# A decoder layer on eight cores: group norm's root as a power on GpSimd, width-two pooling from one subtraction, and preparation work of the first FFN placed elsewhere

### Which function is being tuned?

```python
D_MODEL, BATCH, SEQ, D_FF = 1024, 16, 2048, 2816      # f32 inputs and output
mod = silu(c) @ ada_w + ada_b                          # nine vectors: sh, sc, g for three blocks
x = x + g1 * (0.5 * swiglu(modulate(rms_norm(x), sh1, sc1), ffn1_w13, ffn1_w2))
h = modulate(rms_norm(x), sh2, sc2)
q, k, v, g, u, a_r, a_p = split(h @ w_in)              # 1024 1024 2048 2048 1024 1024 1024
ret = head_group_norm(retention_chunkwise(rope(q), rope(k) / 16, v)) * ret_gn_w   # 4 heads, chunks of 128
y_r = (silu(g) * ret) @ w_ret_branch
y_p = (causal_multiscale_pool(u) @ pool_lin * pool_scale) @ w_pool_branch         # windows 2, 4, 8, 16
x = x + g2 * ((sigmoid(a_r) * y_r + sigmoid(a_p) * y_p) @ w_out)
x = x + g3 * (0.5 * swiglu(modulate(rms_norm(x), sh3, sc3), ffn2_w13, ffn2_w2))
out = rms_norm(x)

def head_group_norm(y, w):        # over the 512 values of a head
    yc = y - mean(y); return yc * rsqrt(mean(yc * yc) + 1e-6) * w

def pool_of_group(u, window):     # trailing mean, the count excludes padding, minus the token
    return (cumsum(u) - lagged(cumsum(u), window)) / minimum(position + 1, window) - u
```

### What does the change do?

The root of the group norm leaves VectorE: GpSimd computes it with a power of -0.5, in four instructions a chunk, after the pooling of the next channel group and before the decayed queries. The pooling group of width two is one subtraction of neighbours, with the half moved into pool_scale. In FFN1 the first pair converts its last w13 block and first three w2 blocks earlier, x1's stores of that pair are issued in the second pair, the fold of pool_lin moves from the third pair to the second and the scaling of W_r from the second to the third, and fewer of GpSimd's weight-casting DMAs are issued beside the second and third pairs, more beside the fourth.

```diff
@@ -203,6 +203,7 @@
     yn = small((4,), F32)
     zn = small((4,), F32)
     nb4 = small((4,), F32)
+    mhalf = small((4,), F32)
     t16 = small((2, 16), F32)
     mask = cst[:, C_MASK:C_MASK + 512]
...
@@ -361,13 +362,9 @@
             load_staged(e, j)
             if j and STAGED[j - 1][0] != "ada":
                 store_cast(STAGED[j - 1])
-            if u[0] == "f13" or u[0] == "f2" and u[3] < 6:
+            if u[0] == "f13" or u[0] == "f2" and u[3] not in (1, 2):
                 x_chunks(2)
-            if u[0] == "f2":
-                x1_stores(e, 0, u[3] - 2)
         store_cast(("f2", 0, 0, 7))
-        x1_stores(e, 0, 6)
-        x1_stores(e, 0, 7)
 
         def load_weights(n):
             use = USES[n]
@@ -413,14 +410,17 @@
                     for _ in range({0: 2, 5: 1, 7: 1}.get(k, 0) if l == 0 else 0):
                         load_staged(e, si[0])
                         si[0] += 1
-                    if (l, p, k) == (0, 2, 10):
-                        for w in B.need("sp", ("ada_used", 12)):
+                    if (l, p, k) == (0, 1, 10):
+                        for w in B.need("sp", ("ada_used", 8)):
                             e.wait_ge(*w)
                         e.dma_start(out=sb(PREP[0], (8, 256), F32), in_=lin_d).then_inc(*B.inc("adak0", "linl", by=16))
                     if l == 1 and p and k in (3, 4):
                         out_stores(e, 2 * p - 5 + k)
-                    if 3 + 2 * l <= k < 7 + 2 * l:
-                        load_residual(e, l, p, k - 3 - 2 * l)
+                    if (l, p) == (0, 1) and k < 4:
+                        x1_stores(e, 0, 2 * k)
+                        x1_stores(e, 0, 2 * k + 1)
+                    if 5 <= k < 9:
+                        load_residual(e, l, p, k - 5)
                 for ds in range(8):
                     weights_for(n)
                     n += 1
...
@@ -449,13 +449,13 @@
             free = [("ada_used", prev[1])]
         else:
             free = [("cast_a", prev), ("cast_b", prev)]
+        if u == ("ada", 10):
+            free += [("pst", 1)]
         if u == ("ada", 14):
-            free += [("pst", 1)]
-        if u == ("ada", 10):
             free += [("wr", 6), ("wr", 7)]
+        if u == ("ada", 15):
+            free += [("rst", 6), ("rst", 7)]
         if u == ("ada", 11):
-            free += [("rst", 6), ("rst", 7)]
-        if u == ("ada", 15):
             free += [("fold", 1, 7)]
         for w in B.need("sp", *free):
             e.wait_ge(*w)
...
@@ -495,7 +495,7 @@
 
     def prep_transfers(e, p, ds):
 
-        if p == 1:
+        if p == 2:
             for k in ((ds - 3,) if 2 < ds < 7 else (4, 5, 6, 7) if ds == 7 else ()):
                 for w in B.need("sp", ("wr", k)):
...
                             ).then_inc(*B.inc(f"adak{k % 2}", "wrl", k, by=16))
-        if p == 2 and ds > 5:
+        if p == 1 and ds > 5:
             nh = ds - 6
...
@@ -608,20 +608,20 @@
                 if l == 0 and p > 0:
                     for w in B.need("pool", ("used", ("f13", 0, p, 0))):
                         e.wait_ge(*w)
-                    cast_dma(3)
+                    cast_dma(2)
                 for i, t in enumerate(nxt):
                     sums(e, ph, t)
                     if l == 0 and p > 0:
-                        cast_dma(2)
+                        cast_dma((0, 1, 1, 5)[p])
                 if l == 0 and p > 0:
                     for w in B.need("pool", ("used", ("f13", 0, p, 8))):
                         e.wait_ge(*w)
-                    cast_dma(1)
-                if l == 0 and p == 2:
+                    cast_dma((0, 1, 0, 1)[p])
+                if l == 0 and p == 1:
                     scale_lin(e)
                 for ds in range(4 * len(nxt)):
                     products(e, ph, nxt[ds // 4], (2 * (ds % 4), 2 * (ds % 4) + 1))
-                    if l == 0 and p == 1 and ds > 1:
+                    if l == 0 and p == 2 and ds > 1:
                         for k in ((ds - 2,) if ds < 6 else (2 * ds - 8, 2 * ds - 7)):
                             scale_w_ret(e, k)
             if l == 0:
...
@@ -694,7 +694,7 @@
 
     def scale_w_ret(e, k):
 
-        for w in B.need("pool", ("wrl", k), ("rst", k - 2) if k > 1 else ("ada_used", 9)):
+        for w in B.need("pool", ("wrl", k), ("rst", k - 2) if k > 1 else ("ada_used", 13)):
             e.wait_ge(*w)
...
@@ -702,11 +702,13 @@
                         op=ALU.mult).then_inc(*B.inc("pool_prep", "wr", k))
 
     def scale_lin(e):
-        for w in B.need("pool", ("ada_used", 13)):
+        for w in B.need("pool", ("ada_used", 9)):
             e.wait_ge(*w)
         e.dma_start(out=sb(PREP[1], (8, 1024), BF16), in_=wp_d.rearrange("a p f -> p a f")).then_inc(
             *B.inc("wplsem", "wpl", by=16))
-        for w in B.need("pool", ("linl",)):
+        e.tensor_scalar(out=vecs[:, V_PS:V_PS + 2], in0=vecs[:, V_PS:V_PS + 2], scalar1=0.5, scalar2=None,
+                        op0=ALU.mult).then_inc(*B.inc("pool_prep", "ps"))
+        for w in B.need("pool", ("linl",), ("ps",)):
             e.wait_ge(*w)
         e.tensor_tensor(out=sb(PREP[0] + 12, (8, 256), BF16), in0=sb(PREP[0], (8, 256), F32),
                         in1=vecs[:, V_PS:V_PS + 8].unsqueeze(2).broadcast_to([128, 8, 256]),
...
@@ -744,6 +746,22 @@
                             in1=qdec.unsqueeze(2).broadcast_to([128, 4, 2, 128]), op=ALU.mult).then_inc(
                 *B.inc("pool_qd", "qd", t, c))
 
+        def root(t, c):
+
+            for w in B.need("pool", ("bn", t, c, 3), ("on", t, c - 1, 3) if c else (("on", t - 1, 3, 3) if t else None),
+                            ("setup",)):
+                e.wait_ge(*w)
+            e.tensor_scalar(out=ve, in0=mv[:, :, 1], scalar1=EPS, scalar2=None, op0=ALU.add).then_inc(
+                *B.inc("pool_nr", "ve", t, c))
+            e.tensor_scalar(out=zn, in0=mv[:, :, 0], scalar1=-1.0, scalar2=None, op0=ALU.mult).then_inc(
+                *B.inc("pool_nr", "zn", t, c))
+            for w in B.need("pool", ("ve", t, c)):
+                e.wait_ge(*w)
+            e.tensor_tensor(out=yn, in0=ve, in1=mhalf, op=ALU.pow).then_inc(*B.inc("pool_nr", "yn", t, c))
+            for w in B.need("pool", ("zn", t, c), ("yn", t, c)):
+                e.wait_ge(*w)
+            e.tensor_tensor(out=nb4, in0=zn, in1=yn, op=ALU.mult).then_inc(*B.inc("pool_nr", "nb4", t, c))
+
         def pool_group(t, g):
 
             U = Ub[g % 2]
...
+                for w in B.need("pool", ("yo", t - 1, 7) if t else ("x1st", 6), ("x1st", 7) if t == 0 else None):
+                    e.wait_ge(*w)
+                e.tensor_tensor(out=pooledT[:, 0:2, :], in0=U[:, :, 15:527], in1=U[:, :, 16:528],
+                                op=ALU.subtract).then_inc(*B.inc("pool_pooled", "pl", t, 0))
+                B.same(("pooled", t, 0), ("pl", t, 0))
+                if first:
+                    for w in B.need("pool", ("pl", t, 0)):
+                        e.wait_ge(*w)
+                    e.memset(pooledT[:, 0:2, 0:1], 0.0).then_inc(*B.inc("pool_pooled", "p16", t, 0))
+                    B.same(("pooled", t, 0), ("p16", t, 0))
+                return
             cur, lag, k = U, 1, 0
             while lag < POOLW[g]:
                 dst = ptmp[k % 2]
...
@@ -805,6 +836,8 @@
             for c in range(4):
                 if c < 3:
                     pool_group(t, c + 1)
+                root(t, c)
+                if c < 3:
                     make_qd(t, c + 1)
                 cast_dma(1)
             for u in ([(1, t + 1)] if t + 1 < NTILES else [(2, 0)]):
...
@@ -948,7 +981,7 @@
             e.wait_ge(*w)
         e.matmul(q[:, :], lhsT=onesb, rhs=sumf[t % 2], start=True, stop=True).then_inc(*B.inc("pe_norm", "msf", t))
 
-    FOLDS = ((), (), (), (0, 1, 2), (3, 4, 5), (6, 7), (8, 9, 10, 11), (12, 13, 14, 15))
+    FOLDS = ((), (), (), (), (0, 1, 2, 3), (4, 5, 6, 7), (8, 9, 10, 11), (12, 13, 14, 15))
 
     def fold(e, take, group, ds):
...
@@ -1190,7 +1223,7 @@
         for k in range(11):
             for t in tiles:
                 if (l, p, t) == (0, 0, 1):
-                    act_cast(e, USES[k + 1])
+                    act_cast(e, USES[k + 1 + k // 9])
                 for sl in range(2):
                     s = 2 * k + sl
                     i = 4 * k + 2 * (t % 2) + sl
@@ -1200,13 +1233,15 @@
                         e.wait_ge(*w)
                     e.activation(out=sa[i % 4], in_=bank("ab", l, t, s, 0)[:, :], func=AF.Silu).then_inc(
                         *B.inc("act_silu", "sa", l, t, s))
+            if (l, p) == (0, 0) and k in (8, 10):
+                act_cast(e, USES[k + 2 + k // 10])
             if l == 1 and p > 0 and k < 2:
                 act_sqrt_f(e, 2 * p - 2 + k)
         nxt = [2 * p + 2, 2 * p + 3] if p + 1 < NPAIRS else ([0] if l == 0 else [])
         ph = (0 if l == 0 else 2) if p + 1 < NPAIRS else 1
         for ds in range(8):
-            if (l, p) == (0, 0) and ds < 7:
```

(55 more changed lines are left out.)

### What does the profiler show before the change?

One profiled execution on the slowest core, in us unless ns is written; L12 is line 12 of the kernel. 1 busy time (PEld: TensorE's weight loads), 2 busy tenths in 40 slices (PEclk: granted clock), 3 DMA queues, 4 the chain that ended last, 5 costly groups with the idle time before them and its releaser, 6 DMA issues.

```text
span 3949.4 us, 51301 instructions; the slowest of 8 cores (3908.7 to 3949.4 us)
## 1 busy us (share of the span) xinstructions
PE 3600.2 (91%) x17120; PEld 1629.9 (41%) x17120; DVE 1528.6 (39%) x2467; ACT 1080.0 (27%) x1618; POOL 1419.5 (36%) x1094
## 2 busy tenths in 40 slices
PE   5977997789899898989989898998989999999997
PEld 1433443334444443444444344444434444444443
DVE  2431551634533526354342635435262132322313
ACT  2222111112103324141432414143241142332312
POOL 4211333222025445463544445354553125141300
PEclk8988999899999999999999899999999999999998
DMA  6857998988855666646466262543635435353331
GB/s 215 244 194 235 225 232 209 246 200 217 207 157 166 160 219 129 223 131 205 153 171 208 97 217 105 195 152 134 226 107 174 142 131 191 114 179 126 120 129 65
DMA packets 175535, 686.14 MB, mean 174 GB/s; under 512 B 17840, under 2 KB 22064, under 8 KB 127152
## 3 DMA queue, kind: packets, MB, share of 16 engines
q1 hardware_dynamic: 153648, 642.50, 50.4%
q0 software_dynamic: 21632, 40.37, 7.9%
HBM read 649.24 MB, written 112.20 MB: 193 GB/s over the span
## 4 chain that ended last, share of the span: by engine, by line
PE 77%; DMA 8%; DVE 7%; issue 3%; POOL 1%; ACT 1%; SPq 1%; DVEq 0%; ACTq 0%; POOLq 0%
PE ps L839 27%; PE ps L906 26%; PE ps L974 17%; DMA arena<-ada_w 5%; PE ps L1118 2%; PE ps L1015 1%; PE ps L1026 1%; DMA arena<-w2a 1%; DMA arena<-w_pool 1%; DVE arena L1588 1%; DMA s_r<-arena 1%; DVE arena L1560 1%; DVE arena L1586 1%; PE ps L1009 1%; DVE arena L1420 1%
## 5 line engine op out<-in xcount | busy, mean ns | idle before, releaser
L906 PE MATMUL ps<-arena 128*128 128x512 bf16 x5632 | 1248.1, 384 | 95.8 <-DVE arena L1461 45.7
L839 PE MATMUL ps<-arena 128*128 128x512 bf16 x5408 | 1192.5, 383 | 51.6 <-DMA arena<-w_pool 13.8
L906 PEld LDWEIGHTS ps<-arena 128*128 128x128 bf16 x5632 | 555.2, 99 | 780.9 <-issue 135.4
L974 PE MATMUL ps<-arena 128*128 128x512 bf16 x3584 | 835.6, 388 | 15.3 <-DVE arena L1553 12.9
L839 PEld LDWEIGHTS ps<-arena 128*128 128x128 bf16 x5408 | 531.9, 99 | 703.4 <-issue 81.3
L688 POOL TENSOR_TENSOR arena<-arena 128x512 f32<-128x512 f32 x184 | 230.8, 1278 | 917.0 <-DVE arena L1372 722.5
L974 PEld LDWEIGHTS ps<-arena 128*128 128x128 bf16 x3584 | 351.8, 99 | 447.9 <-issue 62.0
L1461 DVE TENSOR_TENSOR arena<-arena,ps 128x512 bf16<-128x512 f32 x352 | 240.6, 685 | 702.7 <-PE ps L906 638.0
L1201 ACT ACTIVATE arena<-ps 128x512 f32<-128x512 f32 x352 | 209.4, 597 | 979.8 <-PE ps L906 917.0
L640 POOL TENSOR_TENSOR arena<-arena 128x512 f32<-128x512 f32 x184 | 199.0, 1087 | 712.0 <-DMA arena<-x 711.0
L1167 ACT ACTIVATE arena<-arena 128x512 bf16<-128x512 f32 x184 | 146.6, 810 | 420.9 <-POOL arena L688 407.5
(11 more groups left out here) (97 smaller groups left out, 2376.2 us busy)
## 6 DMA issues: line engine op xcount, KB each, us to landing
arena<-s_in SPq DMA_DIRECT2D x144, 1024.0 KB, 4.9
arena<-x SPq DMA_DIRECT2D x416, 256.0 KB, 5.9
arena<-s SPq DMA_DIRECT2D x77, 1024.0 KB, 8.1
arena<-s SPq DMA_DIRECT2D x56, 704.0 KB, 5.5
arena<-ada_w SPq DMA_DIRECT2D x18, 2048.0 KB, 34.4
arena<-x SPq DMA_DIRECT2D x32, 1024.0 KB, 15.8
x<-arena SPq DMA_DIRECT2D x128, 256.0 KB, 5.8
arena<-s_r SPq DMA_DIRECT2D x32, 1024.0 KB, 4.9
```

Of the source, the lines that this page charges most:

```text
L839: m = e.matmul(out, lhsT=l, rhs=r, start=i == 0, stop=i == len(pairs) - 1)
L906: m = e.matmul(q[:, :], lhsT=wt[:, dc, half * 256 + sl * 128:half * 256 + (sl + 1) * 128], rhs=hF[l][t % 2][:, dc, :], start=dc == 0, stop ...
L974: m = e.matmul(q[:, :], lhsT=wt[:, dc, sl * 128:(sl + 1) * 128], rhs=hM[:, dc, :], start=dc == 0, stop=dc == 7)
```

### How fast was the old version?

| before | |
|---|---|
| time, median of 3 runs | 3929.3 us (lowest 3926.61) |
| profiled execution: time, span of its slowest core | 3950.91 us, 3949.4 us |
| spans of the eight cores | 3908.7 to 3949.4 us |
| busy PE / DVE / ACT / POOL | 3600.2 (91%) / 1528.6 (39%) / 1080.0 (27%) / 1419.5 (36%) us |
| mean granted TensorE clock, core 7 | 0.959 |
| granted clock by stretch: 200 to 400 us, 400 to 500, 1200 to 2800, 3200 to 3600 | 0.88 to 0.90, 1.00, 0.96 to 0.97, 1.00 |
| chain that ended last | PE 77%, DMA 8%, DVE 7%, issue 3% |

### Did it help?

The edit saved 4.3% of the run time.

| | before | after |
|---|---|---|
| runs compared | 3923.5 to 3929.3 us | 3756.5 and 3757.3 us |
| ratio | | 0.9568, 95% interval 0.954 to 0.9596 |
| span of the slowest core of the profiled run, its clock | 3949.4 us, 0.959 | 3755.7 us, 0.976 |
| busy PE / DVE / ACT / POOL | 3600.2 / 1528.6 / 1080.0 / 1419.5 us | 3535.9 / 1377.6 / 1074.4 / 1436.5 us |

The change saves about 170 us, 4.3%. The median of all four runs after, 3806.3 us, is higher because in two of them one die ran at a granted clock of 0.94 to 0.95; where the profiled run of an experiment was of that kind, only the cores of its other die are read.

A forecast was written before the change was run, and what follows sets the result against it. TensorE, busy 91% of the span, was the bound, so only its idle time and slow matmuls could be recovered: 3929 - 80 (mixer) - 25 (first pair) - 10 (other pairs) = 3814 us, range 3750 to 3880.

The forecast's parts named there:

- 0.16 us instructions stretch beside GpSimd: Mixer: VectorE's 128x4 Newton instructions, mostly 0.16 us each, stretch to 2.12 us while GpSimd is in its pooling subtraction.
- Sizes in the mixer: Mixer: 77 us of waits and 19 x 1.2 us of slow matmuls, 100 in all, less 20: 80 us saved.
- The removed wait: Mixer, first matmuls of a chunk's state update: they wait for VectorE to empty a bank, 76.8 us in 19 waits.
- Slow matmuls behind the waits: Mixer, after the state update's waits: eight matmuls took 3.09 us where 1.89 is usual, counted as 19 x 1.2 us.
- New waits: Mixer: new waits on GpSimd would take back 20 us of the 100 us gain.
- GpSimd's four instructions: Mixer, root on GpSimd: four small instructions guessed at 2 us together, with no row showing the power.
- twelve instructions: Mixer: the change takes twelve of the root's small Newton instructions off VectorE.
- FFN1's first pair: FFN1, first pair's W2 phase: three W2 blocks converted before it and x1's stores leaving its queue, 25 us saved.
- FFN1's other pairs: FFN1, second and third pairs: W_r's preparation and late ada_w loads move to the third, fewer casting DMAs soften it; 10 us saved.
- The other side: Mixer and third pair: later root makes TensorE wait 6 us in 24 chunks, W_r's preparation stalls longer; about 3950 us, no gain.
- some 4: Mixer, first chunk: width two loses an addition and a scaling, so the root is ready some 4 us earlier.
- a delay: Mixer, second chunk: the root may be a little late for ScalarE.

### Why the prediction's direction and range held, and which sizes missed

**The main cause.** The mixer gave 113 of the roughly 180 us saved in the median core, and 85 to 106 of them come from moving the group norm's root off VectorE. VectorE works its program in order, and the state additions that free TensorE's PSUM banks stood behind thirteen small instructions of the root. Parts undone one at a time show it (mixer, median us):

| | width two as before | width two as one subtraction |
|---|---|---|
| root on VectorE | 1836.6 | 1829.7 |
| root on GpSimd | 1752.0 | 1723.6 |

With the root alone moved the mixer became 85 us shorter, with the shorter pooling alone 7, with both 113. The wait of TensorE's state update for VectorE was 84.4 us before, absent after the change, and 83.7 us in the changed kernel with only the root put back. The whole mixer of the kernel before (us in total, times, longest):

```profile
PE ps L1026 <- DVE arena L1610: 84.4, 20, 7.5
PE ps L889 <- ACT arena L1276: 23.5, 4, 6.8
PE ps L974 <- DVE arena L1553: 12.9, 9, 2.5
```

It is the freed VectorE and not an earlier root that gave this. With the root moved and the old pooling kept, the root is ready 10.3, 6.6, 8.9 and 2.1 us after the last statistics of a tile's four chunks, 27.9 in sum; in the kernel before it was 9.8, 9.7, 4.6 and 3.7, also 27.8, and the mixer is 85 us shorter all the same.

**VectorE is late because it is blocked, not only because it works.** The prediction said that 0.16 us instructions stretch beside GpSimd. In the kernel before, two of them end when GpSimd's instruction ends (start us, us):

```profile
1495.74 2.35 POOL L781 TENSOR_TENSOR arena<-arena 128x1024 bf16<-128x1024 f32 x1
1495.98 2.12 DVE L1586 TENSOR_TENSOR arena<-arena 128x4 f32<-128x4 f32 x1
...
1498.04 2.13 POOL L742 TENSOR_TENSOR arena<-arena 128x1024 bf16<-128x1024 bf16 x1
1498.21 1.98 DVE L1588 SCALAR_TENSOR_TENSOR arena<-arena 128x4 f32<-128x4 f32 x1
```

The first two end at 1498.09 and 1498.10, the other two at 1500.17 and 1500.19. Over the mixer the two lines had these means (count, busy us, mean ns, idle before):

```profile
L1588 DVE SCALAR_TENSOR_TENSOR arena<-arena 128x4 f32<-128x4 f32 x96 | 44.5, 463 | 10.3 <-DVE arena L1586 0.5
...
L1586 DVE TENSOR_TENSOR arena<-arena 128x4 f32<-128x4 f32 x96 | 40.7, 424 | 7.8 <-DVE arena L1591 0.5
```

All the removed instructions were busy 165.6 us in 32 chunks, 5.2 us a chunk, where thirteen at 0.16 us are 2.1. On this core 62 of the 416 took over 0.4 us, and 52 of these ended within 0.06 us of a GpSimd instruction that had begun before them. The Trainium skill, "SBUF — State Buffer", section "Who interferes with whom", says that a VectorE instruction with two SBUF inputs contends with a GpSimd instruction that reads SBUF, and calls the port pair that they share an exclusive lock. The trace agrees, down to instructions of four elements a partition.

How much of the 84 us is the blocking and how much the plain length of the chain was not separated by a run: none kept Newton's method on VectorE without GpSimd beside it. The trace of the kernel before points to the blocking. In the first and second chunk of a tile the thirteen instructions were busy 8.0 and 7.8 us, in the third and fourth 2.7 and 2.1 (means over the cores). TensorE's state update waited for VectorE 35.2 and 45.8 us in the first and second chunks of the eight tiles on core 7, 3.3 us in the third and not at all in the fourth, with the same thirteen instructions in the program. The chunks differ in other work too, so this is not a proof.

**Sizes in the mixer.** The forecast was 80 us. The removed wait was 84.4 us, not 77, since the window that was read ended before the mixer did. Slow matmuls behind the waits were put at 23 us; between the slowest cores the mixer is 112.5 us shorter and its waits fell from 144.5 to 62.7 us, so about 31 us are left for faster matmuls, at a granted clock of 0.98 instead of 0.96 (TensorE's busy time in the mixer fell by 38 us). New waits were put at 20 us; the state update's waits for ScalarE's copies of projections are 22.4 us and those of the transposes 8.3, of which 4.4 were there before. What the sum left out is that other waits behind the same root shrank too: TensorE's waits for banks held by the normalised copies went from 32.2 to 22.5 us and its 12.9 us for the scores disappeared. GpSimd's four instructions were guessed at 2 us and took 1.9 from the first start to the last end, 1.04 of it the power itself. The forecast said twelve instructions where thirteen leave VectorE, which changes nothing.

**FFN1's first pair.** The forecast was 25 us, from three W2 blocks converted ahead and from x1's stores leaving; it was 35. It rested on 13.7 and 8.5 us of waits that were read as loading and converting W2. The 8.5 us are ScalarE's conversions. The 13.7 us are waits for VectorE's additions of x1, which stand in its program behind conversions that waited 59.1 us for W2's f32 loads, so the reading holds at one remove. What the sum left out is a third wait in the same stretch, for the second pair's first weights, which is also gone after the change:

```profile
PE ps L906 <- DMA arena<-s: 7.8, 1, 7.8
```

Which of the two parts does it was left open:

| first pair, us | stores beside its W2 | stores in the second pair |
|---|---|---|
| conversions as before | 320.9 | 284.8 |
| conversions early | 294.6 | 285.8 |

In the right column (284.8 is from cores 0 to 3) the waits are gone with or without early conversions. With early conversions and the stores beside W2 the waits for conversions are gone, and the one for the second pair's weights is there on all eight cores, 7.7 to 11.6 us. So the stores' leaving is enough for the whole gain, and beside it the early conversions, which the forecast named as a cause, are worth nothing. Whether they would be enough for the conversion waits by themselves is not shown: 294.6 has the stores two steps later than before and the loads of x in their new places as well.

**FFN1's other pairs.** This is the term that missed most in proportion: the forecast was 10 us for exchanging W_r's scaling and the fold and for fewer weight-casting DMAs, and it was 32 in the median core (44 between the slowest ones). It expected the stall on late loads of ada_w, the conditioning's weights, to go with W_r's scaling to the next pair, softened. The stall did: TensorE waits 36.6 us in the fourth pair where it had waited 10.3. After the change:

```profile
PE ps L939 <- DVE arena L1497: 26.8, 2, 24.6
PE ps L939 <- ACT arena L1200: 9.8, 2, 9.1
```

But the kernel before paid more than that in the third pair, 57.4 us on its slowest core:

```profile
PE ps L906 <- DVE arena L1461: 30.2, 3, 28.7
PE ps L839 <- DMA arena<-w_pool: 13.8, 1, 13.8
PE ps L906 <- ACT arena L1167: 13.4, 2, 12.8
```

These are VectorE's gating products behind the conditioning's wait for ada_w, the load of w_pool for the fold, and the modulated x behind W_r's scaling on GpSimd. After the change the third pair has no wait at all, and the wait for w_pool has vanished from all pairs; the forecast counted only the first kind. The second to fourth pairs together (medians of the cores, added), in us:

| | 8, 8, 6 casting DMAs | 5, 4, 11 casting DMAs |
|---|---|---|
| W_r second pair, fold third | 765.1 | 735.3 |
| fold second pair, W_r third | 742.4 | 733.3 |

Either change alone brings 23 to 30 us and both bring 32. The gains are largely one and the same. The upper left cell is the kernel before, whose loads of x and stores of x1 stand elsewhere too, so a part of its distance from the other three can be theirs. That both relieve the loads which the third pair waited for is argued from the waits above and from the DMA engines' share, and was not shown alone: the kernel before had its DMA engines busy 0.98 of the second pair and 0.89 of the third, and 0.77 of the fourth; after it 0.92, 0.85 and 0.92. A block of ada_w landed 34.4 us after its issue before and 25.9 after (medians of the slowest cores), w_pool 41.8 and 24.5.

**The total.** The kernel took 3756.5 and 3757.3 us, at the lower end of the range of 3750 to 3880 and 57 us below the forecast of 3814. The mixer's 33 us are the largest part of that, then the second to fourth pairs with 22 (median core) and the first pair with 10. These add up to 65, since the profiled execution before was longer than the runs compared.

**The other side.** It was said that the root could come later than Newton did, and TensorE wait 6 us in each of 24 chunks. The root did come later, but in one chunk of four. It is ready 6.2, 7.1, 9.3 and 2.1 us after the last statistics of a tile's four chunks (means over the cores), before 9.8, 9.7, 4.6 and 3.7: in the first chunk 3.7 us earlier, where the forecast said some 4; in the second earlier too, where it feared a delay; in the third 4.7 us later. There TensorE's state update waits six times for ScalarE, 16.0 us in all. With width two computed the old way its waits for ScalarE were 45 us, 31.1 of them in the first chunk. So the root's place behind a pooling group costs something, and shortening the pooling of width two is what makes the place good: it is worth 28 us with the root on GpSimd and 7 us without.

### What carries over to other kernels?

When TensorE waits for a bank, look at what stands ahead of the freeing instruction in that engine's program: a chain of tiny instructions costs its own length and each collision with GpSimd (here 2.1 us a chunk without collisions, 8.0 with), and moving it to an engine whose own deadline is later can give more than the wait itself, since the matmuls behind a wait ran slower (eight in 3.09 us instead of 1.89). Before crediting two parts of a change that ease the same resource, expect that one of them may give nearly the whole gain, and undo them one at a time. When deferred work is moved to another stage, add up every wait that it causes in the old stage, not only the one that will follow it.

### What was not expected of the hardware?

A VectorE instruction on four elements a partition took 2.12 us instead of 0.16, as long as the rest of a GpSimd instruction that had begun 0.24 us earlier. VectorE's instructions with one SBUF input were stretched as well: the addition of epsilon on 128x4 values took up to 1.94 us, at least 0.17. GpSimd's power on 128x4 values took 1.04 us where its other 128x4 instructions took 0.20 to 0.23. The benefit of the shorter pooling depended fourfold on where the root was computed (28 against 7 us).
